# A one-time weight slot over bias and queries, with the second residual's squares folded in 2 KB

**Profiler page.** The page is one execution under the profiler, slowest core; times in us unless marked ns, Lnnn a source line. Parts: engine busy times, 40 slices in busy tenths (PEclk is TensorE's granted clock), DMA queues, the critical chain, the costliest instruction groups (busy, mean ns, idle before and its releaser), DMA issues.

```text
span 616.0 us, 6273 instructions; the slowest of 8 cores (605.5 to 616.0 us)
## 1 busy us (share of the span) xinstructions
PE 543.6 (88%) x2474; PEld 289.4 (47%) x2474; DVE 181.6 (29%) x286; ACT 187.3 (30%) x311; POOL 47.7 (8%) x67
## 2 busy tenths in 40 slices
PE   4999999999999999999989999999877676775665
PEld 3887566666766657654644444443222121231211
DVE  3595525649554484644422000000000000000000
ACT  5572647665643574423321111010100010000000
POOL 1122001001211020123002000000000000000000
PEclk9888998999999999999989988889999999999999
DMA  7999999997788799989999999999999999999995
GB/s 234 330 327 349 342 331 307 350 325 282 260 267 309 266 338 327 349 301 328 324 348 340 331 348 347 328 340 337 340 347 341 345 332 326 353 349 346 328 349 180
DMA packets 29525, 198.71 MB, mean 323 GB/s; under 512 B 3336, under 2 KB 4232, under 8 KB 6328
## 3 DMA queue, kind: packets, MB, share of 16 engines
q1 hardware_dynamic: 28080, 195.31, 93.3%
q0 software_dynamic: 752, 2.27, 1.6%
q10 hardware_dynamic: 664, 0.73, 0.3%
HBM read 197.38 MB, written 0.92 MB: 322 GB/s over the span
## 4 chain that ended last, share of the span: by engine, by line
PE 62%; DMA 31%; ACT 2%; DVE 2%; issue 1%; POOL 1%; SPq 0%; ACTq 0%; DVEq 0%
PE acc L731 26%; DMA raw_R<-in_w_gate_up 11%; PE acc L719 10%; PE acc L720 9%; PE acc L721 9%; DMA raw_X<-in_w_down 6%; DMA raw_X<-in_w_gate_up 5%; DMA raw_R<-in_w_down 5%; DMA gxw<-in_gate_x_w 2%; PE acc L744 2%; DMA raw_R<-in_w_in 1%; DVE w_lo_R L1618 1%; PE aux L750 1%; PE aux L806 1%; POOL rs L576 1%
## 5 line engine op out<-in xcount | busy, mean ns | idle before, releaser
L731 PE MATMUL acc<-raw_R,x2T 128*64 128x512 f32 x552 | 133.9, 621 | 23.8 <-DMA raw_R<-in_w_gate_up 23.4
L1618 DVE TENSOR_TENSOR w_lo_R<-raw_R,w_hi 128x1024 fp32r<-128x1024 f32 x61 | 75.8, 1256 | 67.6 <-ACT w_hi L1235 67.5
L731 PEld LDWEIGHTS acc<-raw_R,x2T 128*64 128x64 f32 x552 | 39.0, 141 | 104.4 <-issue 69.7
L719 PE MATMUL acc<-w_hi,xT 128*128 128x512 f32 x188 | 78.6, 418 | 1.6 <-DVE xT L1260 1.3
L720 PE MATMUL acc<-w_lo_R,xT 128*128 128x512 f32 x188 | 75.7, 403 | 0.0
L721 PE MATMUL acc<-w_hi,xT 128*128 128x512 f32 x188 | 75.6, 402 | 0.0
L1235 ACT ACTIVATE w_hi<-raw_R 128x1024 fp32r<-128x1024 f32 x61 | 62.8, 1051 | 25.9 <-DMA raw_R<-in_w_in 15.0
L1590 DVE TENSOR_TENSOR hT<-gate,acc 128x256 f32<-128x256 f32 x11 | 4.6, 421 | 214.9 <-ACT gate L1207 214.9
L1202 ACT ACTIVATE accs<-acc,rs 128x512 f32<-128x512 f32 x22 | 15.1, 687 | 135.2 <-PE acc L731 129.9
L719 PEld LDWEIGHTS acc<-w_hi,xT 128*128 128x128 f32 x188 | 36.8, 196 | 18.5 <-issue 7.8
L731 PE MATMUL acc<-raw_R,hT 128*64 128x512 f32 x128 | 31.2, 603 | 14.2 <-DMA raw_R<-in_w_down 14.2
(11 more groups left out here) (223 smaller groups left out, 512.5 us busy)
## 6 DMA issues: line engine op xcount, KB each, us to landing
raw_R<-in_w_gate_up SPq DMA_DIRECT2D x65, 1024.0 KB, 31.8
raw_R<-in_w_in SPq DMA_DIRECT2D x37, 1024.0 KB, 23.1
raw_X<-in_w_gate_up SPq DMA_DIRECT2D x15, 1024.0 KB, 32.9
raw_R<-in_w_down SPq DMA_DIRECT2D x15, 1024.0 KB, 32.7
raw_R<-in_w_out SPq DMA_DIRECT2D x14, 1024.0 KB, 8.8
raw_W<-in_w_gate_up SPq DMA_DIRECT2D x8, 1024.0 KB, 33.7
raw_R<-in_xk_w SPq DMA_DIRECT2D x4, 1024.0 KB, 10.2
raw_R<-in_xq_w SPq DMA_DIRECT2D x4, 1024.0 KB, 15.3
```

The source lines that it names most:

```text
L719: pe.matmul(to, x_h, hi[:, k, :], start=first, stop=False)
L731: mm = pe.matmul(bank(g)[k * T:(k + 1) * T, :], stationary(g, tiles[n]), raw_of(c)[:, k, :], start=i == 0, stop=n >= len(tiles) - KT)
L1618: dve.tensor_tensor(lo_of(w), raw_of(w), w_hi[:, n % RING].bitcast(F32), ALU.subtract).then_inc(lo_ready, KT)
```

**Old kernel.**

- median of 3 runs: 617.02 us (616.34 to 617.26)
- the profiled execution: 617.67 us
- its span on the slowest core (7): 616.0 us
- spans of the 8 cores: 605.5 to 616.0 us
- TensorE busy (pipelined, so not the same as at its peak): 88% of the span
- VectorE, ScalarE, GpSimd busy: 29%, 30%, 8%
- DMA: 198.71 MB, mean 323 GB/s
- issue to landing, median of the 65 gate and up loads into R slots: 31.8 us

**Task.**

```python
h = rmsnorm(x, attn_norm)
q, k, v, xr, yr = split(h @ w_in)            # 5 x 1024 columns
o_attn = diff_attention(qknorm(q), qknorm(k), v, rel_bias, lam)
o_rnn = rmsnorm(rg_lru(conv(xr)) * gelu(yr), rnn_out_norm)
x = x + concat(o_attn, o_rnn) @ w_out                                # "x2"
x = x + cross_attention(rmsnorm(x, xattn_norm), mem, ...) @ xo_w     # "x3", 4 heads, 256 memory tokens
g, u = split(rmsnorm(x, ffn_norm) @ w_gate_up)                       # 2 x 5632 columns
x = x + (silu(g) * u) @ w_down
```

**Modification.** A new slot, `ONCE`, lies on the 8 KB at which `bias` (12 to 16 KB of the work area) and the queries `qT` (16 to 20 KB) are until the last scores are made. It opens after chunk 85, for which the load waits for VectorE's reading of the last scores (`aux_free` of `("qk", 3)`). It is given to one block, the second of `xv` (chunks 112 and 113), and is not put back.

The tile `sq` lay at 16 to 20 KB too. The squares of x3 stay there, and ScalarE's first of them waits until chunk 113 has been read, as does the first write of `vm` at 12 KB. The squares of x2 (in the code's words residual 2, `i` = 0) move to 26 KB, in a tile of 2 KB that holds two quarters: the first quarter is the sum, the second takes each following quarter in turn. So ScalarE's third square waits for GpSimd's first addition, and its fourth for the second one.

```diff
-          "R13": WORK + 4, ... "R16": WORK + 48.875,
+          "R13": WORK + 4, ... "R16": WORK + 48.875, "ONCE": WORK + 12,
-         "R16": GATE_C[1] + HALF, "R11": AT_C[3] + 1, "R12": RSS_C, "R13": XQ_C + 2,
+         "R16": GATE_C[1] + HALF, "R11": AT_C[3] + 1, "R12": RSS_C, "ONCE": QK_C[3] + LEAD + 1, "R13": XQ_C + 2,
 def _take(until, tenant):
-    _open.append((until, s, tenant))
+    if s != "ONCE":
+        _open.append((until, s, tenant))
+ONCE_UNTIL = max(LAST_OF[_b] for _b, _s in SLOT.items() if _s == "ONCE")
-        qT, sq = work(16, "qT", [P, H, 2 * T]), work(16, "sq", [P, KD, T])
+        qT = work(16, "qT", [P, H, 2 * T])
+        sq = [work(26, "x2_sq", [P, 8, T]), work(16, "x3_sq", [P, KD, T])]
+                    if slot == "ONCE":
+                        b, r = AUX[("qk", 3)]
+                        sp.wait_ge(aux_free[b], r + 1)
                 for j in range(1, 4):
                     pool.wait_ge(s_sq, 4 * i + j + 1)
                     if j > 1:
-                        pool.wait_ge(pool_s, mine.n)
-                    pool.tensor_tensor(sq[:, 0:4, :], sq[:, 0:4, :], sq[:, 4 * j:4 * j + 4, :], ALU.add).then_inc(pool_s, mine.one())
-                pool.wait_ge(pool_s, mine.n)
+                        pool.wait_ge(s_added, 3 * i + j - 1)
+                    at = slice(4 * j, 4 * j + 4) if i else slice(4, 8)
+                    pool.tensor_tensor(sq[i][:, 0:4, :], sq[i][:, 0:4, :], sq[i][:, at, :], ALU.add).then_inc(s_added, 1)
+                pool.wait_ge(s_added, 3 * i + 3)
                 if c == LAST["xv"] + LEAD:
                     act.wait_ge(w_used, LAST["xv"] + 1)
+                    act.wait_ge(w_used, ONCE_UNTIL + 1)
             def stream(n):
...
-                act.activation(sq[:, at, :], xres[:, at, :], ACT.Square).then_inc(s_sq, 1)
+                if 2 <= n < 4:
+                    act.wait_ge(s_added, n - 1)
+                if n == 4:
+                    act.wait_ge(w_used, ONCE_UNTIL + 1)
+                to = at if n >= 4 else slice(0, 4) if n == 0 else slice(4, 8)
+                act.activation(sq[n // 4][:, to, :], xres[:, at, :], ACT.Square).then_inc(s_sq, 1)
```

More of the change, by code:

```diff
@@ L199 @@
 PLACES = {"R0": 116.875, "R7": 60.875, **{f"R{n}": 60.875 + 8 * n for n in (1, 2, 3, 4, 5, 6, 8, 9)}, "R10": WORK + 56.875, "R11": WORK + 32.75, "R12": WORK + 40.75,
-          "R13": WORK + 4, "R14": WORK + 64.875, "R15": WORK + 72.875, "R16": WORK + 48.875,
+          "R13": WORK + 4, "R14": WORK + 64.875, "R15": WORK + 72.875, "R16": WORK + 48.875, "ONCE": WORK + 12,
           "W0": 12.875, "W1": 20.875, **{f"X{n}": 28.875 + 8 * n for n in range(4)}}
 OPENS = {**{f"R{n}": -1 for n in (0, 1, 2, 3, 4, 5, 6, 7, 10, 14, 15)}, "R8": LAST["xr0"] + 6, "R9": LAST["xr0"] + 6,
-         "R16": GATE_C[1] + HALF, "R11": AT_C[3] + 1, "R12": RSS_C, "R13": XQ_C + 2,
+         "R16": GATE_C[1] + HALF, "R11": AT_C[3] + 1, "R12": RSS_C, "ONCE": QK_C[3] + LEAD + 1, "R13": XQ_C + 2,
          **{f"X{n}": AT["v1", 2 * n + 1] for n in (1, 2, 3)}, **{n: LAST["xv"] for n in ("W0", "W1", "X0")}}
@@ L410, in build @@
         xq_squared, xmax, xweighed = (sem(n) for n in ("xq_squared", "xmax", "xweighed"))
-        gained, s_sq, s_summed = (sem(n) for n in ("gained", "s_sq", "s_summed"))
+        gained, s_sq, s_added, s_summed = (sem(n) for n in ("gained", "s_sq", "s_added", "s_summed"))
         silu_done, mul_done, picked, staged = (sem(n) for n in ("silu_done", "mul_done", "picked", "staged"))
@@ L634, in _ @@
                     if j > 1:
-                        pool.wait_ge(pool_s, mine.n)
-                    pool.tensor_tensor(sq[:, 0:4, :], sq[:, 0:4, :], sq[:, 4 * j:4 * j + 4, :], ALU.add).then_inc(pool_s, mine.one())
-                pool.wait_ge(pool_s, mine.n)
-                pool.tensor_tensor(sq[:, 0:2, :], sq[:, 0:2, :], sq[:, 2:4, :], ALU.add).then_inc(s_summed, 1)
+                        pool.wait_ge(s_added, 3 * i + j - 1)
+                    at = slice(4 * j, 4 * j + 4) if i else slice(4, 8)
+                    pool.tensor_tensor(sq[i][:, 0:4, :], sq[i][:, 0:4, :], sq[i][:, at, :], ALU.add).then_inc(s_added, 1)
+                pool.wait_ge(s_added, 3 * i + 3)
+                pool.tensor_tensor(sq[i][:, 0:2, :], sq[i][:, 0:2, :], sq[i][:, 2:4, :], ALU.add).then_inc(s_summed, 1)
                 powers(*names)
@@ L854, in step @@
                         for n in range(2):
-                            mm = pe.matmul(to[h * T:(h + 1) * T, 0:1], sq[:, n, :], over[:, 0:1], start=n == 0, stop=n == 1)
+                            mm = pe.matmul(to[h * T:(h + 1) * T, 0:1], sq[kind == "ss3"][:, n, :], over[:, 0:1], start=n == 0, stop=n == 1)
                 if kind == "xqss":
```

**Forecast.** DMA queue bounds the end through `W0`'s landing: the slot's 1.7 us gain is given back by 1.75 us delay and a 5.7 us landing, netting +0.2 on the 617.02 median, 617.2 us; range 615.0 to 618.8.

**After the run.** Change in run time: +0.36%.

The changed kernel takes 617.91 us (median of 20 runs) against 616.13 us (20 runs) before: ratio 1.0036, 95% interval 1.0023 to 1.0049. It is slower by 1.8 us by the medians and 2.2 by the ratio. Three of the 20 executions before and one of the 20 after were in a slower state (649 us and more): the medians are over all, the ratio leaves these out. Measured a second time, beside the experiments, the ratio came out at 1.0035 (1.0020 to 1.0050). The range of the prediction held 617.91 us; the likeliest case (no difference that can be told) did not come.

The account below looks back on a forecast made before the run.

Parts of the forecast that it names:

- the likeliest case: Whole kernel: no difference that can be told, 617.2 us, own range 616.3 to 618.0; chance 0.53.
- The end is the queue's, and only empty queue counts: DMA to the end: the last block's landing ends the kernel; an edit counts only by time the queue is empty.
- Only what moves cores 6 and 7 moves the time: Spans: cores 6 and 7 end last, at 615.2 and 616.0 us, so only moving these two changes the time.
- the 1.2 us of movement: Sign of being wrong: spans of cores 6 and 7 moving by more than 1.2 us.
- The slot fills gaps worth 1.7 us: DMA gaps at 212 to 216 and 264 to 276 us: one more queued block puts the queue 1.7 us ahead.
- Rival 4: The slot does nothing because the queue is full anyway; only the delay acts, up to +0.95, 618.0 us; chance 0.04.
- ScalarE's third square at 288.6, L1384 at 1.22, L1558 late by 1.75, L750 at 290.4: Around x2's squares: third square 4.0 us late awaiting GpSimd, keys' multiplication taking 1.22 us, VectorE 1.75 late, TensorE resuming at 290.4.
- From 300 us on 1.75 us of delay on TensorE: TensorE up to chunk 135: work runs 1.75 us late, ends 1.4 and 2.4.
- the pause of 3.4 us: TensorE idle for 3.4 us before L750, listed among the signs of being right.
- `W0` lands in 4.7 to 6.7 us from an idle queue: First load into `W0`, after chunk 135: meeting an idle queue it takes 4.7 to 6.7 us, middle 5.7.
- The landing of `W0` fixes the end: Landing at 315.0 us (core 6) and 316.7 (core 7): if later by x, so are all loads behind it.
- Slower as a rival at 0.21: Delay outweighs: L1384 stays at 1.74, delay 2.3, lone landing 6.7, giving 618.8 us; chance 0.21.

Follow-up runs that it names:

- experiments 1 to 5: Variants on one chip against the kernel before: addition reordered, small squares alone, slot alone, changed kernel with TensorE's pause filled, small squares with fill; ratios 0.9994 to 1.0021.
- experiment 1: Changed kernel with GpSimd's first addition of x2's squares moved ahead of the keys' powers; ratio to the kernel before 0.9994, again 1.0002.
- experiment 6: Kernel before, with 10 constant matrix products (2.39 us) put in at chunk 109 to make TensorE late; ratio to the kernel before 1.0032.
- experiment 4: Changed kernel with 12 constant matrix products put into TensorE's pause before x2's fourth quarter; ratio to the kernel before 0.9996.
- experiment 7: Changed kernel with GpSimd's first addition ahead of the keys' powers, plus 10 constant products at chunk 109 making TensorE late; ratio to the kernel before 1.0006.

**Why the prediction was right and where it failed.**

The forecast was a difference of +0.2 us, and +2.2 us came. That 617.91 us lies near the forecast 617.2, and even in the likeliest case's own range (616.3 to 618.0), is in part luck: the three executions that the forecast started from had a median of 617.02, and the 20 have 616.13.

- *The end is the queue's, and only empty queue counts*: held. 101.4 to 101.7 MB by 318 us go with ratios of 1.0021 to 1.0036, and 101.9 to 102.4 MB with 0.9994 to 1.0006. The changed kernel's two traces have 101.5 MB on average, 0.8 less than the second trace of the kernel before (102.3); at that trace's steady 337 GB/s these are 2.4 us, and the measured loss is 2.2. The first trace of the kernel before had 101.6 MB, and its execution was the longer one too: 617.67 us against 615.11.
- *Only what moves cores 6 and 7 moves the time*: did not hold. They lay 5.6 us and more behind the others in the first trace alone. After the change their spans are 613.2 and 610.4 us, which is more than the 1.2 us of movement that the prediction had listed as a sign of being wrong.
- *The slot fills gaps worth 1.7 us*: the term that failed first. The gap was in the trace, and so was the wait behind it (the second block of `g0` waiting for chunk 113). But it stood right behind a stretch of lower granted clock in the same trace, and neither the second trace nor those of experiments 1 to 5 have it. There the slot shows no gain: experiment 1 has 0.9994, with 0.9980 (1.2 us) as its lower end, so 1.7 us are excluded. That the lower clock made the gap, by making TensorE late at chunk 113, is argued from the order in time and from experiment 6, in which lateness alone made one; no run lowers the clock there by itself. Rival 4, that the slot does nothing, is what these runs show; the prediction gave it 0.04.
- *ScalarE's third square at 288.6, L1384 at 1.22, L1558 late by 1.75, L750 at 290.4*: measured 288.67, 1.21, 1.75 and 290.44. The shorter L1384 rests on GpSimd being idle beside it. The Trainium skill (SBUF - State Buffer, Who interferes with whom) has it that a VectorE instruction with two SBUF inputs contends with one of GpSimd that reads SBUF; the earlier trace rows and the 1.21 and 0.73 after agree, and so does experiment 1, where one of GpSimd's additions starts beside it again (279.93 and 280.00 on core 7) and it takes 1.74.
- *From 300 us on 1.75 us of delay on TensorE*: **the step that failed, and the one that made the kernel slower.** Measured 3.0 to 4.5, against the 24.0 that seven of the eight cores had before. The prediction named the pause of 3.4 us itself and laid all work behind it at full clock, though its own trace had the row of 5.35 us shown above. The first products of `xq` ran at half the clock: 6.13 us in place of 3.65 on core 7 (4.98 to 6.49 us over the eight). With the clock kept (experiment 4) the delay is 1.9, so the term of the engines alone was right.
- *`W0` lands in 4.7 to 6.7 us from an idle queue*: 4.9 to 6.7 us on the 8 cores after. Counted from the mark, it landed on average 2.4 us later than in the first trace, and 1.8 later from second trace to second trace, about what was lost. The prediction's estimate from the Trainium skill (DMA: Bandwidth & Descriptors, Anatomy of one DMA), 4.4 us, lies below all eight. The page states its fit for loads issued from GpSimd, and these come from SyncE.
- *The landing of `W0` fixes the end*: the twelve traces bear it out. Averaged over the cores and counted from each span's start, it landed at 308.1 to 309.6 us in the seven profiled executions that took 613.3 to 615.9 us, and at 310.1 to 311.0 in the five that took 616.4 to 618.3. In experiment 7 it landed 1.9 us sooner than in 6. Of this, 1.2 us were there already at the mark and 0.7 came behind it, so how much of the 1.6 us is the slot's head start is not shown.
- *Slower as a rival at 0.21*: its time, 618.8, had the right sign. It was to decide from a sum of delay and landing of 8.7 us on, and that sum came: 9.2 us on average of the cores. But its mechanism (L1384 staying long) did not happen; the clock made the delay.

What stays open: how often an execution has the stretch of 0.81 in this place, and with it how often the slot pays. Of the two traces of the kernel before, one has it.

**What to carry to other kernels.**

A wait added to an engine that is idle anyway is priced by what stands behind it on every engine down to TensorE, and then once more by TensorE's clock: if a pause such as this one (3.75 us) opens there, price the first products behind it at half the clock too, and look for a row in the trace before that already shows the price. Two ways out are cheap: put the producer of the awaited value ahead of unrelated work in its engine's order, or give TensorE something to do. And before a gap in a trace is taken for a property of the kernel, look at the granted clock of the stretch before it; an extra slot showed no gain here without lateness, and with TensorE made late it came with 0.26%.

**What had not been expected of the hardware.**

A pause of 3.75 us on TensorE was followed by a fall of the granted clock on all eight cores, down to 0.50 on core 7, and the next 16 records took between 4.98 and 6.49 us on the cores of the same run, against 3.65 at full clock: the cost of one and the same pause spread over 1.5 us. Twelve products on constants (2.94 us) in that pause kept the clock at 1.00. Idle stretches of 1.47 and 0.52 us, with 1.97 us of small products between them, were followed by 16 records in 5.35 us on core 7 in the kernel before; one of its traces has such slow records on seven cores, the other on three. And one DMA stretch that the first trace showed at a share of 0.81 was at 1.01 in another execution of the same program, in which TensorE kept its clock.
